# Two steps of the S5 recurrence per gather on GpSimd, and TensorE's S5 output part at 36 gathers instead of 56

**Trace summary.** The page is one execution under the profiler, slowest core; times in us unless marked ns, Lnnn a source line. Parts: engine busy times, 40 slices in busy tenths (PEclk is TensorE's granted clock), DMA queues, the critical chain, the costliest instruction groups (busy, mean ns, idle before and its releaser), DMA issues.

```text
span 3759.0 us, 36935 instructions
## 1 busy us (share of the span) xinstructions
PE 2836.7 (75%) x9988; PEld 1227.3 (33%) x9988; DVE 2505.1 (67%) x6218; ACT 1368.2 (36%) x3779; POOL 1448.8 (39%) x1493
## 2 busy tenths in 40 slices
PE   7899786876779889858677787878556776655565
PEld 5565432332334324413334343234212222211121
DVE  7710388668646668977688565589767556766774
ACT  2410123335334433233345444243234443433343
POOL 0500033347534333344374343343344234454442
PEclk9989998988789989978888899999778887877788
DMA  5433299998989999999989999999999789999995
GB/s 170 139 123 118 84 405 396 403 346 321 353 352 419 418 416 406 359 418 415 376 337 396 357 419 418 415 411 404 390 422 420 303 313 386 420 422 421 406 394 224
DMA packets 246572, 1326.57 MB, mean 353 GB/s; under 512 B 53136, under 2 KB 65936, under 8 KB 106320
## 3 DMA queue, kind: packets, MB, share of 16 engines
q0 software_dynamic: 156672, 1140.92, 75.0%
q1 hardware_dynamic: 89696, 183.30, 13.8%
HBM read 1305.87 MB, written 18.25 MB: 352 GB/s over the span
## 4 chain that ended last, share of the span: by engine, by line
DMA 34%; issue 17%; DVE 16%; PE 16%; ACT 4%; SPq 4%; POOL 3%; DVEq 0%; POOLq 0%; ACTq 0%
DMA ring<-in_uv,idxu 31%; PE psC L678 7%; DVE ring L1418 7%; PE psF L365 4%; SPq L1543 2%; SPq L1531 2%; PE psF L639 2%; PE psF L561 2%; POOL ring L1491 2%; DVE sih L1255 1%; DMA o_y<-xn 1%; DVE srep L1251 1%; DMA su<-xaT 1%; DVE sih L1260 1%; ACT dg L921 1%
## 5 line engine op out<-in xcount | busy, mean ns | idle before, releaser
L1491 POOL DMA_INDIRECT ring<-in_uv,idxu x1088 | 1266.4, 1164 | 2112.9 <-PE psC L678 1382.8
L678 PE MATMUL psC<-ring,dg 128*64 128x512 f32 x4352 | 1304.8, 726 | 730.8 <-ACT dg L921 729.4
L1418 DVE CUSTOM_DVE_ANT_0 ring<-ring,xn2c 128x1024 f32<-128x1024 f32 x1088 | 1318.5, 1227 | 731.9 <-DMA ring<-in_uv,idxu 722.8
L678 PEld LDWEIGHTS psC<-ring,dg 128*64 128x64 f32 x4352 | 337.6, 156 | 1549.6 <-issue 1547.5
L910 ACT ACTIVATE act<-dot 128x2 f32<-128x2 f32 x544 | 110.5, 203 | 1585.2 <-DVE dot L1418 1583.7
L365 PE MATMUL psF<-xnT,wr 128*128 128x384 f32 (+1 forms) x1728 | 569.3, 481 | 7.1 <-DVE V L1176 5.4
L365 PEld LDWEIGHTS psF<-xnT,wr 128*128 128x128 f32 x1728 | 325.0, 193 | 279.8 <-issue 98.5
L921 ACT ACTIVATE dg<-fold,coef 128x64 f32<-128x64 f32 x1088 | 321.2, 340 | 39.7 <-PE psC L678 37.9
L914 ACT ACTIVATE coef<-act,gw 128x1 f32<-128x1 f32 x1088 | 261.1, 287 | 18.0
L365 PE MATMUL psF<-xn2T,wr 128*128 128x384 f32 (+1 forms) x768 | 256.3, 479 | 1.2 <-ACT xn2T L830 1.2
L910 ACT ACT_TABLE_LOAD x145 | 186.0, 1283 | 30.7 <-DVE dot L1418 28.3
(11 more groups left out here) (250 smaller groups left out, 2432.0 us busy)
## 6 DMA issues: line engine op xcount, KB each, us to landing
wr<-in_w_wq SPq DMA_DIRECT2D x48, 512.0 KB, 7.9
ring<-in_uv,idxu POOLq DMA_INDIRECT x1088, 12.5
wr<-in_w_xb SPq DMA_DIRECT2D x24, 512.0 KB, 7.8
wr<-in_w_gb SPq DMA_DIRECT2D x24, 512.0 KB, 6.8
wr<-w_m SPq DMA_DIRECT2D x24, 512.0 KB, 5.6
wr<-in_w_ga SPq DMA_DIRECT2D x24, 512.0 KB, 7.8
wr<-in_w_gp SPq DMA_DIRECT2D x24, 512.0 KB, 7.7
wr<-in_w_yb SPq DMA_DIRECT2D x24, 512.0 KB, 7.7
```

The source lines that it names most:

```text
L678: ins = nc.tensor.matmul(psC[TS * half:TS * (half + 1), ab, :], dg[:, G % DIAGS, :], ring[:, G % RING, D + 512 * half:D + 512 * (half + 1) ...
L1418: ins = v.tensor_tensor_reduce(ring[:, G % RING, 0:D], ring[:, G % RING, 0:D], xn2c[:, side_of(G, o), :], 1.0, 0.0, ALU.mult, ALU.add, dot ...
L1491: pool.indirect_dma_start(out=ring[:, G % RING, :], out_offset=None, in_=a["uv"], in_offset=bass.IndirectOffsetOnAxis(ap=idxu[:, u % 2, k: ...
```

**Old kernel.**

- time before, median of 3 runs: 3765.84 us (3759.93 to 3766.31)
- profiled execution, its own time: 3760.84 us
- its span: 3759.0 us
- busy: TensorE: 2836.7 us (75%)
- busy: VectorE: 2505.1 us (67%)
- busy: GpSimd: 1448.8 us (39%), of it 1266.4 in 1088 gathers
- busy: ScalarE: 1368.2 us (36%)
- chain of waits that ended last: DMA 34%, issue 17%, VectorE 16%, TensorE 16%, GpSimd 3%
- DMA, mean over the span: 353 GB/s

**Computes.**

```python
xn = rms_norm(x, g_mix); proj = xn @ w_in            # xa | xb | gb | ga | gb_pre
ya, ... = s5_branch(xa, ...)                         # h[t] = A h[t-1] + B u[t], complex, 32 groups x 64 states
yb, ... = rglru_branch(xb, gb, ...)
x = x + (sigmoid(ga) * (ya @ w_a) + sigmoid(gb) * (yb @ w_b)) @ w_out
...
u = u_tab[idx]                                       # 8 heads x 16 experts for each row
act = gelu(einsum('thkd,td->thk', u, tb)); coef = g * act
v = v_tab[idx]; x = x + einsum('thk,thkd->td', coef, v)
```

**Change tried.** GpSimd does two steps of the recurrence ahead of each gather instead of one, over half as many gathers; the sample rows' states follow the last step as before. TensorE's S5 output part is placed nb/2 + 12 gathers behind its input part instead of nb + 8: 36 instead of 56 in the second part (nb = 48), 28 instead of 40 in the third (nb = 32). No instruction is added or taken away.

```diff
         def s5_steps(c):
 
             k = PARTS[c]
-            yield from till(mark[c, "m1", 3] + k.nb + 8)
+            yield from till(mark[c, "m1", 3] + k.nb // 2 + 12)
             pe.wait_ge(g.chain_ok, c + 1)
...
             for b in range(k.nb):
-                yield at + 1 + b
+                yield at + 1 + b // 2
                 to = b + 1 if b + 1 < k.nb else k.nbt
                 own(nc.gpsimd.tensor_tensor(cp_t[:], A8[:], V[:, b].unsqueeze(1).broadcast_to([P, 2, 2, PAIRS]), ALU.mult))
                 own(nc.gpsimd.tensor_tensor(cp_u[:], cp_t[:, :, 0, :], cp_t[:, :, 1, :], ALU.add))
                 own(nc.gpsimd.tensor_tensor(V[:, to], V[:, to], cp_u[:], ALU.add))
             if k.sample:
-                yield at + 2 + k.nb
+                yield at + 2 + k.nb // 2
                 pool.wait_ge(g.h0_in, 16)
```

**Forecast.** The prediction took GpSimd to set the gathers' pace beside the recurrence and the DMA elsewhere. It added a 22 us loss from bunching to 3766 us and took off a 14 us return: 3774 us, range 3742 to 3800.

**Effect.** The edit cost 0.62% of the run time.

| | before | after |
|---|---|---|
| time, median | 3765.52 us (3759.93 to 3766.31, 4 runs) | 3788.39 us (3785.72 to 3792.28, 4 runs) |
| ratio to before | | 1.0062, 95% interval 1.0047 to 1.0076 |
| span of the profiled execution | 3759.0 us | 3783.9 us |
| first and last gather issued at | 468.0 and 3702.5 us | 475.8 and 3727.4 us |

The change makes the kernel 22.9 us slower. The gathers themselves take 3251.6 us from the first issue to the last, 17.1 more than before.

What follows compares the result with a forecast made beforehand.

Steps and rivals of the forecast that it cites:

- That GpSimd is nearly full there: Beside the recurrence GpSimd is busy 2.7 us of 3.6 us a gather, and issue after each step takes most of a microsecond.
- The loss of 22 us by bunching: Gathers with two steps take 5.3 us where the DMA needs about 3.3; step-free gathers can't outrun the DMA: 22 us lost.
- The return of 14 us: Gain from the earlier output part in the second part: about 8 us between 930 and 960 us, about 6 us at its front's end.
- The 8 us: Between 930 and 960 us TensorE waits for gather 56 and the recurrence, DMA at 0.76; about 8 us of idling goes.
- The 6 us at the crowded end: The second part's front ends some 16 gathers earlier; its crowded end, DMA at 0.82, gives back about 6 us.
- the forecast expected little: In the third part TensorE's own products fill the stretch up to the recurrence's end, so there is little to win.
- The way to a faster kernel that the forecast named: Steps run near 1 us once VectorE starves; bunching costs some 4 us, 14 to 20 us gain remain: 3752 us; faster 0.35.

**Why the prediction was right in its direction and too small in its size.**

**The main cause.** Beside the recurrence GpSimd was already the engine that set the gathers' pace, and the change puts its work, unchanged in amount, on half as many gathers. There the DMA starves (busy 0.71 of the time instead of 0.91 in the second part, 0.68 instead of 0.89 in the third), and the gathers that are afterwards free of steps can't make that up, since the DMA then sets their pace: 3.0 us a gather in an undisturbed stretch, at a busy share of 1.01. With the two steps per gather alone, and TensorE's S5 output part (the matmuls that read the recurrence's states) where it was, the kernel took 3794.9 us against 3767.7 (ratio 1.0071, interval 1.0050 to 1.0092); the whole change costs 22.9 us (1.0062). With the steps left out of both parts it took 3730.7 us, so the recurrence held the kernel before up by 37 us.

The measured time lies in the forecast's range of 3742 to 3800 us, but that range covers a gain as well as a loss, and slower had a chance of 0.43 against 0.35 for faster. That the time falls inside is partly the range's width; the terms of the sum tell more. Below, the lag of a gather is by how many microseconds it is issued later than in the kernel before, each kernel counted from its own first gather; between executions it moves by up to 6 us without any change.

**That GpSimd is nearly full there: right.** The forecast reckoned 3.6 us a gather with one step and 5.3 with two. The 24 gathers with two steps in the second part took 5.1 us each (123.0 us in all, 92.3 before, which is 3.8 each), the 16 in the third 5.0 (79.8 us, 58.3 before, 3.6 each). The timeline of GpSimd in the third part after the change:

```profile
1908.57 0.99 POOL L1491 DMA_INDIRECT ring<-in_uv,idxu  x1 [0.83 <-PE psC L678]
1909.58 0.33 POOL L1460 TENSOR_TENSOR cp_t<-A,V 128x64 f32<-128x64 f32 x1
1909.98 0.25 POOL L1461 TENSOR_TENSOR cp_u<-cp_t 128x32 f32<-128x32 f32 x1
1910.31 1.11 POOL L1462 TENSOR_TENSOR V<-V,cp_u 128x32 f32<-128x32 f32 x1
1911.50 0.32 POOL L1460 TENSOR_TENSOR cp_t<-A,V 128x64 f32<-128x64 f32 x1
1911.90 0.25 POOL L1461 TENSOR_TENSOR cp_u<-cp_t 128x32 f32<-128x32 f32 x1
1912.23 0.25 POOL L1462 TENSOR_TENSOR V<-V,cp_u 128x32 f32<-128x32 f32 x1
1913.32 0.98 POOL L1491 DMA_INDIRECT ring<-in_uv,idxu  x1 [0.83 <-POOL V L1462]
...
1918.85 0.98 POOL L1491 DMA_INDIRECT ring<-in_uv,idxu  x1 [0.83 <-POOL V L1462]
```

From one gather to the next 4.75 and 5.53 us pass, and GpSimd is never idle but for 0.83 us ahead of each gather and under 0.1 us between two operations.

**The loss of 22 us by bunching: right in its sum, wrong in its parts.** The two steps per gather alone cost 27.2 us by the medians (interval 19 to 35) and 22.9 by the lag of the last gather. The forecast took the DMA's idling under the bunched steps, 36 us in the second part and 20 in the third (48 and 32 less 12 for a ring that runs ahead, which no run shows by itself), less its idling under the single steps of before, 16 to 25 and 12 to 15. Counted against the kernel that leaves the steps out, the lag grows with bunched steps by 37 us in the second part (gathers 107 to 192) and by 22 in the third (449 to 520): as forecast. With the single steps of before it grows by 28 and by 8. So what the steps cost before was mis-sized, too small in the second part and too large in the third. The change in the second part alone cost 9.2 us (1.0027) where the forecast has 11 to 20, in the third part alone 15.1 us (1.0044) where it has 5 to 8.

**The return of 14 us: the step that failed.** The forecast took 8 us from TensorE's wait for its placed turn and for the recurrence between 930 and 960 us, where the DMA stood at 0.76, and 6 us from the crowded end of the second part's front.

The 8 us were not there. In the kernel before TensorE waited for the recurrence only 3.2 us, ahead of 973 us; between 930 and 960 us it worked off the gathers as they came, and the waits that ended there, five with 24.9 us, were all for the gathers' coefficients:

```profile
951.37 3.68 PE L678 MATMUL psC<-ring,dg 128*64 128x512 f32 x8 [2.93 <-ACT dg L921]
...
973.44 3.08 PE L467 MATMUL psF<-uT,wr 128*128 128x48 f32 x16 [3.18 <-POOL carry L1472]
```

Of the 8.23 MB that the DMA moved in these 30 us 8.19 were gathers, eight of them, 3.8 us each: its 0.76 was GpSimd's pace with nothing else to move, not idling that TensorE caused. After the change the stretch stands at 1.01, but there the steps are over by 922 us; with the two steps per gather and the output part left late, the DMA stands at 0.91 from 930 to 980 us, against 0.78 before.

The 6 us at the crowded end were there. The last of the expert scores' matmuls came 11 gathers sooner (348 gathers issued instead of 359; the forecast reckoned 16). The windows of these matmuls (line 585), columns TensorE and its weight loads, PEclk, DMA share and GB/s, with two steps per gather alone:

```profile
1580.00:1590.00 10.00, 0.94 (x6) 0.74 (x6) 1.00 0.84 278
1590.00:1600.00 10.00, 0.83 (x6) 0.83 (x6) 1.00 0.79 307
1600.00:1610.00 10.00, 0.94 (x6) 0.74 (x6) 0.96 0.81 295
```

and with the whole change, where the scores are done by 1590 us:

```profile
1560.00:1570.00 10.00, 0.83 (x6) 0.83 (x6) 1.00 0.93 340
1570.00:1580.00 10.00, 0.94 (x6) 0.74 (x6) 0.96 1.02 394
1580.00:1590.00 10.00, 1.40 (x6) 1.21 (x6) 0.67 1.01 385
```

From gather 352 to 384 the lag falls by 7.5 us with the whole change and by 1.7 with the two steps alone; with no steps on GpSimd it falls by 5.6 us with the early output part and by 0.3 with the late one. But the same work costs as much where it lands, right behind the steps: from gather 131 to 192 the lag falls by 21.7 us with the two steps alone and by 15.6 with the whole change, and without steps by 13.2 us with the late output part and by 8.2 with the early one. From gather 107 to 384 the whole change loses 6.7 us and the two steps alone 7.4, no more than one execution differs from another. In the third part, where the forecast expected little, nothing came back (14.6 us lost from gather 449 to 520 with the whole change, 14.3 with the two steps alone). So the return is 4 us by the medians with steps (27.2 less 22.9, well inside the intervals), and without steps the early and the late output part took 3731.2 and 3730.7 us. The forecast read the DMA's low share as caused by TensorE's wait, and counted the gain at the front's end without asking what the moved work would displace where it then stands.

**The way to a faster kernel that the forecast named.** It was that the steps would fall to near 1 us once VectorE starves, so that bunching would cost only 4 us. They did get cheaper: their three instructions sum to 156.8 us instead of 175.3 over 128 steps. That is 18.5 us of GpSimd's time. Beside the gathers a step's instructions went from 1.6 to 1.3 us, not to 1, and a gather with two steps still took 5.0 to 5.1 us, far above the DMA's 3.0 to 3.3.

**What to carry to other kernels.**

Where an engine that issues transfers is itself nearly full over a stretch, work moved closer together on it lengthens the stretch's first half and finds no slack in the second, if the transfers are the limit there: take the issue engine's time per transfer, waits included, and compare it with the transfer's own time over a stretch longer than the buffers cover. Here the ring holds eight gathers: steps bunched ahead of every second gather cost nothing, steps bunched over 24 and 16 gathers cost 9 and 15 us, and what lies between was not tried. An engine that stands still may also be waiting for the pace of another: look at what ended its waits before its idle time is called a gain. Idle time of another engine at one place is a gain only if the work pulled into it doesn't displace other work at the place where it lands; the two kernels without steps, output part late and early, show that here (3730.7 and 3731.2 us). And where small operations have to stand between transfers, it can pay to group them: two steps ahead of every second gather, at the same mean rate as one ahead of each, took 3752.2 us against 3765.2.

**What the runs showed of the hardware that was not expected.**

A gather that follows a step on GpSimd starts 0.83 us after it in 76 of 79 cases of the trace before; one that follows a gather and waits for nothing starts 0.30 us after it. A step's own operations, each of which waits for the one before, are only 0.08 us apart, so that wait alone does not explain the 0.83; what does was not tried. Over the 80 steps beside the gathers the 0.53 us of difference are up to 42 us of GpSimd's time, a third of what the steps' own instructions take there (175.3 us in all steps before, less 50.8 us of the first 48, which run ahead of the gathers: 124.5).

GpSimd's small operations wait for VectorE's dot products. The last operation of a step takes 0.25 us in the median and up to 1.33 us before the change; the dot product (line 1418, two inputs in SBUF) takes 1.23 us. All 61 operations of the steps that began during a dot product in the trace before, and all 36 after, ended 0.11 to 0.18 us behind it. Two lines of the timeline after the change, VectorE's and GpSimd's:

```profile
1914.22 1.23 DVE L1418 CUSTOM_DVE_ANT_0 ring<-ring,xn2c 128x1024 f32<-128x1024 f32 x1 [2.90 <-DMA ring<-in_uv,idxu]
1914.32 1.30 POOL L1460 TENSOR_TENSOR cp_t<-A,V 128x64 f32<-128x64 f32 x1
```

The step's first operation, 0.33 us when alone, begins 0.1 us behind the dot product and ends 0.17 us behind it. The Trainium skill ("SBUF — State Buffer", "SBUF: two separate sides") says that a VectorE instruction with two SBUF inputs and a GpSimd instruction that reads SBUF share a pair of ports which the one that starts first holds for its whole length, while the other is blocked; the trace agrees for VectorE's starting first.

The time ahead of the first gather varies between executions of the same instructions: 468.0 to 478.7 us among the eight profiles. From 60 to 100 us TensorE's granted clock, whose levels are 1.2 and 2.4 GHz, was 0.88 of the upper one on the mean in the execution that began its gathers at 468.0 us and 0.67 in the one at 475.8; in the 60 us ahead of that TensorE had been busy for 42.1 and 42.0 us, at 0.97 in both. Why it differs was not tried; the 17.1 us of the gathers are the part of the two spans' difference that belongs to the change.
